# Attention steps interleaved with projection chains, in one layer of a hybrid decoder trunk

## The diff under test

Projection chains become units: a rope unit is two chains and three VectorE operations, a v unit one or two chains, a c-h-b unit three chains with the convolution behind them. Only the q, k and v units of the first sub-tile run ahead of the attention; the other 24 units form a list from which every attention step takes one and places its chains between the step's own pieces. They use two PSUM banks (6 and 7) in turn; the transposes get one bank (5) and the output of p·v one (4) where each had two. In the normalisation of p, ScalarE does one quarter, VectorE one and GpSimd two, where ScalarE and VectorE did two each. The sample attention takes the same step form, and its padded queries are copied by GpSimd alone. Units that are left over run after the attention. Cut diff:

```diff
...
-        ptx = [LT(bank[i].phys, bank[i].ap.bitcast(BF16).rearrange("p (a b) -> p a b", a=8), 0, 2, (8, 128)) for i in (6, 7)]
+        ptx = [LT(bank[i].phys, bank[i].ap.bitcast(BF16).rearrange("p (a b) -> p a b", a=8), 0, 2, (8, 128)) for i in (5,)]
...
             def mixer(g, norm, nxt):
...
+                W = {}
+                pick = dict(banks=bank[0:4], n=0, r=0)
+                def pbank():
+                    pick["n"] += 1
+                    return pick["banks"][(pick["n"] - 1) % len(pick["banks"])]
+                def slots():
+                    pick["r"] += 2
+                    return pick["r"] % 4, pick["r"] % 4 + 1
+                def get(*js):
+                    for j in js:
+                        if j not in W:
+                            W[j] = w1024(wmi[j])
+                def drop(*js):
+                    wfree(*[W.pop(j) for j in js])
+                def rope_unit(j, jp, s, dst, last, f32_out=None):
+                    n, st = s.n, {}
+                    def one():
+                        get(j, jp)
+                        st["a"] = pbank()
+                        st["r"] = slots()
+                        proj(W[j], s.c0, s.c1, st["a"])
+                    def two():
+                        st["b"] = pbank()
+                        proj(W[jp], s.c0, s.c1, st["b"])
+                        if last:
+                            drop(j, jp)
+                    def e1():
+                        tt(rp(st["r"][0], slice(0, n)), st["a"](slice(0, n)), cosT(slice(s.c0, s.c1)), ALU.mult)
+                    def e2():
+                        r0, r1 = st["r"]
+                        tt(rp(r1, slice(0, n)), st["b"](slice(0, n)), sinT(slice(s.c0, s.c1)), ALU.mult)
+                        tt(dst, rp(r0, slice(0, n)), rp(r1, slice(0, n)), ALU.add)
+                        if f32_out is not None:
+                            f32_out(r0, r1)
+                    return [one, two], [e1, e2]
...
+                def k_unit(s):
+                    return rope_unit(8, 9, s, kT(slice(128 + s.c0, 128 + s.c1)), s.idx == 2,
+                                     k_out(s) if g.i == 1 and s.idx == 2 else None)
+                def q_unit(j, s):
+                    return rope_unit(j, 4 + j, s, qT(j, slice(s.c0, s.c1)), s.idx == 2)
...
+                def chb_unit(i, s):
+                    n, st = s.n, {}
+                    ms = msubs[s.idx]
+                    def c_():
+                        get(11 + i, 15 + i, 19 + i)
+                        st["c"] = pbank()
+                        st["r"] = slots()
+                        proj(W[11 + i], s.c0, s.c1, st["c"])
+                    def h_():
+                        st["h"] = pbank()
+                        proj(W[15 + i], s.c0, s.c1, st["h"])
+                    def b_():
+                        st["b"] = pbank()
+                        proj(W[19 + i], ms.c0, ms.c1, st["b"])
+                        if s.idx == 2:
+                            drop(11 + i, 15 + i, 19 + i)
+                    def e1():
+                        copy(rp(st["r"][0], slice(0, n)), st["c"](slice(0, n)), eng="act")
+                    def e2():
+                        r0, r1 = st["r"]
                         for (c0, c1, typ) in parts(g, s):
                             r = slice(c0 - s.c0, c1 - s.c0)
                             dst = uT(i, slice(2 + c0, 2 + c1)) if typ == 'p' else usx(i, slice(32, 96))
-                            tt(dst, rp(0, r), B_(r), ALU.mult)
-                    wfree(wc, wh)
...
-                            r = slice(c0 - s.c0, c1 - s.c0)
-                            cvt = rp(1, r)
+                            tt(dst, rp(r0, r), st["h"](r), ALU.mult)
...
                                 u0, u1, u2 = (uT(i, slice(c0 + d, c1 + d)) for d in range(3))
                             else:
@@ -768,8 +833,73 @@
...
+                    def e3():
+                        r1 = st["r"][1]
+                        tt(gcv(i, slice(ms.c0, ms.c1)), rp(r1, slice(0, ms.n)), st["b"](slice(0, ms.n)), ALU.mult)
+                    return [c_, h_, b_], [e1, e2, e3]
+                if g.i == 1:
...
+                def qkv(s):
+                    return [k_unit(s)] + [q_unit(j, s) for j in range(4)] + [v_unit(s)]
+                q = Queue()
+                for ui, (chs, evs) in enumerate(qkv(subs[0])):
+                    chs[0]()
+                    if ui == 1:
+                        norm.rb(norm.subs[2])
+                        q.q += norm.hs(norm.subs[2])
+                    for ch in chs[1:]:
+                        ch()
+                    if ui == 0:
+                        norm.flush()
+                        norm.stat(norm.subs[2])
+                        preload(AF.Exp)
+                    q.pop(3)
+                    for ev in evs:
+                        ev()
+                    q.pop(3)
+                q.pop()
+                pick["banks"] = bank[6:8]
+                fill = qkv(subs[1]) + qkv(subs[2]) + [chb_unit(i, s) for i in range(4) for s in subs]
+                late = []
+                def step(first=None, second=None, evs_first=None, evs_second=None, third=None):
+                    for f in late:
+                        f()
+                    late.clear()
+                    chs, evs = fill.pop(0) if fill else ([], [])
+                    if chs:
+                        chs[0]()
+                    if first:
+                        first()
+                    if evs:
+                        evs[0]()
+                    if evs_first:
+                        evs_first()
+                    if second:
+                        second()
+                    if len(chs) > 1:
+                        chs[1]()
+                    if evs_second:
+                        evs_second()
+                    if len(evs) > 1:
+                        evs[1]()
+                    if third:
+                        third()
+                    if len(chs) > 2:
+                        chs[2]()
+                        late.append(evs[2])
+                attention(g, step, fill)
+                preload(AF.Sqrt)
+                while fill:
+                    step()
+                for f in late:
+                    f()
...
+            def attention(g, step, fill):
...
-                obs = {}
+                ob = bank[4]
...
                         o_, i_, sc_ = pn4(sl, hp), pb4(sl, hp), st4(sl, slice(12 + hp, 13 + hp))
-                        if hp % 2 == 0:
+                        if hp == 0:
                             act(o_, i_, AF.Copy, scale=sc_)
+                        elif hp == 2:
+                            ts(o_, i_, sc_, None, ALU.mult)
                         else:
-                            ts(o_, i_, sc_, None, ALU.mult)
+                            OP("pool", lambda e, o_=o_, i_=i_, sc_=sc_: e.tensor_scalar(out=o_.ap, in0=i_.ap, scalar1=sc_.ap, scalar2=None, op0=ALU.mult),
+                               [i_, sc_], [o_])
                 def trs(i):
-                    sl = i % 2
-                    px = ptx[sl]
                     for hp in range(4):
                         for hf in range(2):
-                            tr(px(4 * hf + hp), pn4(sl, hp, slice(hf * 128, hf * 128 + 128)), identb())
+                            tr(ptx[0](4 * hf + hp), pn4(i % 2, hp, slice(hf * 128, hf * 128 + 128)), identb())
...
-                    copy(pT4(sl), ptx[sl](), eng="dve")
...
                 def PV(i):
                     c0, nq, kvh, mi, v0, v1 = batches[i]
                     sl = i % 2
                     ph = (64 * kvh, 64 * kvh + 64)
-                    if kvh == 0:
-                        obs[c0] = o_bank()
-                    ob = obs[c0]
                     mm(ob(p=ph), Vtok(v0, slice(kvh * 64, kvh * 64 + 64)), pTf(sl, slice(0, 512)), True, False)
                     mm(ob(p=ph), Vtok(v1, slice(kvh * 64, kvh * 64 + 64)), pTf(sl, slice(512, 1024)), False, True)
...
                 for it in range(nb + 2):
                     a, b_, c_ = it, it - 1, it - 2
-                    if 0 <= c_ < nb:
-                        trs(c_)
-                        pT_copy(c_)
-                    if a < nb:
-                        S_mm(a)
-                    if 0 <= c_ < nb:
-                        PV(c_)
                     if 0 <= b_ < nb:
                         exps(b_)
-                    if 0 <= b_ < nb:
-                        den_pn(b_)
-                    if a < nb:
-                        max_min(a)
-                    if 0 <= c_ < nb:
-                        att_copy(c_)
+                    if 0 <= c_ - 1 < nb:
+                        att_copy(c_ - 1)
+                    def first():
+                        if 0 <= c_ < nb:
+                            trs(c_)
+                    def ev1():
+                        if 0 <= c_ < nb:
+                            pT_copy(c_)
+                    def second():
```

(196 more changed lines are left out.)

1 line of the change is left out of this document (removed).

## The computation

```python
q, k, v, gate_b, gate_c, hc = jnp.split(h @ mix_w_in[i], SPLITS, axis=-1)
q = rope(q.reshape(b, l, N_Q_HEADS, HEAD_DIM), pos)
k = rope(k.reshape(b, l, N_KV_HEADS, HEAD_DIM), pos)
v = v.reshape(b, l, N_KV_HEADS, HEAD_DIM)
att = swa_prompt(q, k, v, attn_sink[i])        # prompt: 128-row blocks, keys of the own and the previous block
att, k_keep, v_keep = swa_sample(q, k, v, past[0][i], past[1][i], attn_sink[i], pos)   # sample: cached keys + 4 new
u_ext = jnp.concatenate([conv_hist, gate_c * hc], axis=1)
conv = causal_dwconv(u_ext, conv_w[i], l)      # 3 taps
mix = jnp.concatenate([att, gate_b * conv], axis=-1) @ mix_w_out[i]
...
def sink_softmax(s, mask, sink):
    s = jnp.where(mask, s, -jnp.inf)
    sk = sink.astype(jnp.float32)[..., None, None]
    m = jnp.maximum(jnp.max(s, axis=-1, keepdims=True), sk)
    p = jnp.exp(s - m)
    return p / (jnp.sum(p, axis=-1, keepdims=True) + jnp.exp(sk - m))
```

## The kernel as it stood

| | |
|---|---|
| time, median of 3 runs | 2675.98 us (2674.7 to 2676.87) |
| time of the profiled execution | 2674.52 us |
| its span | 2672.9 us |
| granted TensorE clock, mean | 0.953 |
| PE busy | 2476.5 us (93%) |
| VectorE, ScalarE, GpSimd busy | 844.2, 615.2, 196.1 us |
| chain that ended last | PE 83%, DVE 8%, ACT 3%, issue 3%, DMA 2% |

### Its profile

One profiled execution on the slowest core, in us unless ns is written; L12 is line 12 of the kernel. 1 busy time (PEld: TensorE's weight loads), 2 busy tenths in 40 slices (PEclk: granted clock), 3 DMA queues, 4 the chain that ended last, 5 costly groups with the idle time before them and its releaser, 6 DMA issues.

```text
span 2672.9 us, 45089 instructions; the slowest of 8 cores (2667.9 to 2672.9 us)
## 1 busy us (share of the span) xinstructions
PE 2476.5 (93%) x16668; PEld 1569.0 (59%) x16668; DVE 844.2 (32%) x1788; ACT 615.2 (23%) x1474; POOL 196.1 (7%) x375
## 2 busy tenths in 40 slices
PE   4999997799999998999999999659999999979997
PEld 2556552366666665666666665236666666646664
DVE  2221435642222214321332143554221321262212
ACT  3111116221111112212231112612111112132111
POOL 0001110000100010001000111000000000000000
PEclk9999995799999999999999999569999999989998
DMA  9544440134434442245564455003443444323442
GB/s 210 88 64 66 60 69 1 24 64 77 77 62 80 73 71 48 48 77 77 109 149 73 68 88 76 3 9 60 74 73 61 76 72 71 57 46 66 70 66 68
DMA packets 72406, 184.98 MB, mean 69 GB/s; under 512 B 9376, under 2 KB 24032, under 8 KB 72160
## 3 DMA queue, kind: packets, MB, share of 16 engines
q0 software_dynamic: 53424, 157.18, 36.1%
q1 hardware_dynamic: 18768, 24.90, 3.5%
HBM read 329.25 MB, written 11.99 MB: 128 GB/s over the span
## 4 chain that ended last, share of the span: by engine, by line
PE 83%; DVE 8%; ACT 3%; issue 3%; DMA 2%; DVEq 0%; SPq 0%; ACTq 0%
PE ps_gupair L359 67%; PE ps_bk L359 16%; ACT sb_reg L407 2%; DMA sb_xs<-xin 2%; DVE sb_hT L380 2%; DVE sb_st L823 1%; DVE sb_rp L380 1%; DVE sb_reg L388 1%; DVE sb_ovl L375 1%; DVE sb_reg L380 0%; DVE sb_xs L380 0%; DVE sb_rp L388 0%; ACT sb_sqr L407 0%; DVEq L1206 0%; DVE sb_st L390 0%
## 5 line engine op out<-in xcount | busy, mean ns | idle before, releaser
L359 PE MATMUL ps_gupair<-sb_hT,sb_wring 128*128 128x384 bf16 (+4 forms) x9504 | 1477.9, 318 | 24.6 <-DVE sb_ovl L375 20.6
L359 PEld LDWEIGHTS ps_gupair<-sb_hT,sb_wring 128*128 128x128 bf16 x9504 | 930.7, 98 | 560.2 <-issue 45.2
L375 DVE TENSOR_TENSOR sb_ovl<-sb_rp,ps_gupair 128x384 bf16<-128x384 f32 (+5 forms) x580 | 305.1, 526 | 1019.4 <-PE ps_gupair L359 999.4
L407 ACT ACTIVATE sb_rp<-ps_gupair 128x384 f32<-128x384 f32 (+4 forms) x528 | 248.3, 471 | 1000.6 <-PE ps_gupair L359 998.4
L359 PE MATMUL ps_gupair<-sb_ovl,sb_wring 128*128 128x384 bf16 (+4 forms) x2304 | 382.7, 316 | 4.4 <-DVE sb_ucar L372 3.0
L359 PE MATMUL ps_bk<-sb_ovl,sb_wring 128*128 128x384 bf16 (+4 forms) x2304 | 383.6, 316 | 0.3 <-DVE sb_xs L375 0.2
L407 ACT ACTIVATE sb_sqr<-sb_xs 128x384 bf16<-128x384 f32 (+4 forms) x336 | 165.3, 503 | 741.1 <-DVE sb_xs L380 520.9
L359 PEld LDWEIGHTS ps_gupair<-sb_ovl,sb_wring 128*128 128x128 bf16 x2304 | 216.3, 98 | 117.7 <-issue 5.8
L359 PEld LDWEIGHTS ps_bk<-sb_ovl,sb_wring 128*128 128x128 bf16 x2304 | 217.1, 98 | 116.0 <-issue 3.5
L327 POOL DMA_DIRECT2D sb_wring<-wgu x176 | 93.0, 530 | 1568.8 <-PE ps_gupair L359 1357.2
L380 DVE SCALAR_TENSOR_TENSOR sb_hT<-sb_xs,sb_cst,ps_bk 128x384 bf16<-128x384 f32 (+4 forms) x280 | 145.1, 584 | 10.8 <-PE ps_bk L359 10.8
(11 more groups left out here) (102 smaller groups left out, 766.0 us busy)
## 6 DMA issues: line engine op xcount, KB each, us to landing
sb_wring<-wgu POOLq DMA_DIRECT2D x176, 512.0 KB, 6.2
sb_wring<-wd POOLq DMA_DIRECT2D x128, 352.0 KB, 5.1
sb_wring<-wmi POOLq DMA_DIRECT2D x46, 256.0 KB, 5.0
y_main<-sb_reg SPq DMA_DIRECT2D x4, 1536.0 KB, 13.1
sb_xs<-xin SPq DMA_DIRECT2D x3, 1536.0 KB, 40.0
sb_wring<-wmo POOLq DMA_DIRECT2D x16, 256.0 KB, 4.2
y_main<-sb_reg SPq DMA_DIRECT2D x2, 1024.0 KB, 8.5
sb_xs<-xin SPq DMA_DIRECT2D x4, 400.0 KB, 17.8
```

The lines of the kernel that those rows point to most:

```text
L359: OP("pe", lambda e: e.matmul(out.ap, lhsT=lhsT.ap, rhs=rhs.ap, start=start, stop=stop), [lhsT, rhs], [out])
L375: OP(eng, lambda e: e.tensor_tensor(out=out.ap, in0=a.ap, in1=b.ap, op=op), [a, b], [out])
L407: OP("act", lambda e: e.activation(out=out.ap, in_=in_.ap, func=func, **kw), rd, wr)
```

## On the chip

Faster: a run takes 4.0% less time than it did.

The changed kernel takes 2568.61 us, median of 4 runs (2567.54 to 2571.09); its time stands to that of the kernel before as 0.9601, 95% interval 0.9582 to 0.9619. The gain is about 107 us. The profiled execution took 2569.08 us, with a span of 2567.4 us. In some runs of these kernels the cores of one die were granted a lower clock and took longer; times and ratios here are medians of the other runs.

The account below looks back on a forecast made before the run. TensorE was taken to bound almost the whole kernel, except the mixer; 148 us of removable time, less 43 us of step idleness and a few microseconds for query copies, left a gain of about 103 us: 2573 us, range 2535 to 2622.

Parts of the forecast that it names:

- a circle of waits: Mixers' attention stretches: TensorE stands between the pieces of each batch, 4.95 us from one maximum to the next.
- An upper bound of 148 us: Three attention stretches: the time that would go if TensorE were never idle and kept its clock.
- about 1 us of idle time in each of 43 steps: Attention steps with chains: TensorE idleness expected to remain from in-order dependencies on four engines, 43 us in all.
- GpSimd's query copies: Sample attention: TensorE waits for these copies, a few microseconds.
- three stretches of 256 us: The attention stretches before the change, 256 us together, with TensorE work of 108 us as busy time multiplied by clock.
- The change adds almost no work: Whole change: it moves chains of 8 matmuls, about 1.25 us each at full clock, from dense stretches into attention gaps.
- one of four reasons: Attention steps: VectorE's maximum plus rope or convolution, ScalarE's exponentials, GpSimd's half normalisation, two PSUM banks for fills.
- steps of 11 us: Attention steps: slow GpSimd normalisation gives 11 us instead of about 6, 215 us more, about 2790 us; chance slower 0.06.
- The units in the steps keep the granted clock high: Attention steps: TensorE seldom pauses, so the clock, 0.66, 0.64 and 0.50 before, should stay high.

## Review

### Why the prediction was right

The forecast was 2573 us with a range of 2535 to 2622; 2568.61 us was measured.

The main cause of the gain: projection chains (8 matmuls of one weight tile over a sub-tile) that used to run in dense stretches of their own now run in gaps of the attention that cost little or nothing. With the chains taken out of the attention steps, and all else of the change kept, the kernel took 2686.1 us, 118 us more, and 0.4% more than the kernel before. With chains that nobody reads put into the empty steps it took 2674.0 us, 12 us less than with the steps empty. So the steps as a whole take two or three chains for less than nothing. The 105 us from there to the changed kernel are dense time that is no longer needed: from a group's first projection chain to its first maximum it takes 19.7 and 18.4 us in place of 95.0 and 90.9, 148 us less; 8 us of that come back in the batches, whose chains are now read, and 35 us behind them, where five units are left over.

**TensorE stands idle in the attention, in a circle of waits (maximum, exponentials, normalisation, transposes).** Right. In the two mixers it was idle for 99.4 us before and 41.7 us after.

**An upper bound of 148 us, less about 1 us of idle time in each of 43 steps and a few microseconds for GpSimd's query copies, makes a gain of 103 us.** Right in sum, but in part by luck. The bound was worked out for three stretches of 256 us, with TensorE's work taken as busy time multiplied by the granted clock. That product gave too little: for group 0's mixer before it is 158.80 x 0.80 = 127.0 us, while the same matmuls took 132.9 us at a clock of 1.00 in the kernel with the normalisation back on two engines. For both mixers the figures are about 248 and 272.7 us (the latter with a clock of 0.95 in group 1). On the other hand the bound left out the rest of the mixers. Over the whole mixers it is 421.4 less 272.7, or 148.7 us: the two errors happened to cancel. Of these 148.7 us the changed kernel left 41.7 us as idle time and 8.1 us as longer busy time (280.8 us in place of 272.7), and 99 us went. The idle time is near the 43 us and a few more that were allowed for, and the wait for the query copies is 5.4 us. It is not spread as assumed. Group 0 has 14.8 us in its mixer of 20 attention steps; group 1 has 26.8 us, of which 11.4 us are two waits of the sample attention (5.4 for the query copies, 6.0 for the transposed p). Nor did the sum hold the 4.9 us that were gained between the two mixers and 2.4 us behind the second; 3.0 us of the first are a wait of the output projection for a copy on VectorE, which is gone.

**The change adds almost no work.** Right for TensorE, whose instruction count is the same (16668), but not for GpSimd. Half of the normalisation moved to an engine that takes 1032 ns for a quarter that VectorE does in 353 and ScalarE in 508 ns, and two of them stand one after the other between the reciprocal and the transposes. With the normalisation back on two engines the kernel took 2548.4 us: this part of the change costs 20 us, and 32 us when the steps have no chains. The forecast named GpSimd's half as one of four reasons for the 1 us of idle time per step, and as the way to a time above the kernel before, with steps of 11 us; it gave it no price of its own. The steps with two chains measured 5.6 to 6.5 us, and 4.5 to 5.1 us without GpSimd; with three chains the two kernels are alike.

The Trainium skill, page "GPSIMD Engine Reference", section "Engine selection", advises VectorE for elementwise work and calls one-input operations on GpSimd roughly line-rate. The trace agrees with the advice and not with that rate for this operation (128x256, f32 in, bf16 out): 1032 ns against 353 ns, 2.9 times. At VectorE's 353 ns, GpSimd's two quarters would take 0.7 us in place of 2.1 (an estimate from these two durations), about as long as two quarters on VectorE; most of the 20 us should then not be there, which no run here shows.

**The units in the steps keep the granted clock high.** Right, and it was part of the sum: the mixers' clock went from 0.80 and 0.74 to 0.99 and 0.94, which took 41 us out of TensorE's busy time. But the clock alone is not the cause. With unread chains in the steps the clock in group 0's batches was 1.00 too, and the mean clock of the whole run 0.99 as in the changed kernel, and the kernel gained only 12 us over empty steps at 0.50. The Trainium skill, page "TensorE: Matmul & The Clock Gate", section "What's actually happening", says that the default state is throttled and that activity releases it; the trace agrees: 0.50 (1.2 GHz) where the empty steps leave TensorE idle between the pieces, 1.00 (2.4 GHz) with chains between them. If the clock were the whole cause, the unread chains would have brought most of the gain; they brought 22.8 us in the batches and gave 14.3 us of it back behind them, in the sample attention above all, where chains don't fit for nothing.

**Not separated.** An empty step is slower than before even without GpSimd, 5.63 against 4.95 us. The trace suggests the new order within a step as the reason: the maximum now stands ahead of the normalisation and waits 1.12 us for the scores, where before it followed the normalisation without a wait. But the single PSUM banks of the transposes and of p·v came with it, and neither was tried alone. The other parts, chains regrouped and the sample attention in steps, make up for it and more, with a net gain of about 22 us; how much each of them gives was not tried either.

### What to carry to other kernels

Where a latency-bound stretch has gaps on the engine that bounds the rest, fill them with independent pieces of work from the neighbouring dense stretches, in units of the size of a gap, and give them buffers of their own; to know whether there is room, put work that nobody reads into the gaps and time it. Look apart at stretches whose waits are of another kind: in the sample attention the extra chains were not free. An estimate by total work at full clock, plus about 1 us of idle time per step, was within 5 us here, though two errors in the bound cancelled; where a row at full clock has the same matmuls, take the work from it and not from busy time multiplied by the clock.

When work is spread over a third engine, price the operation on that engine and ask whether it lies on the circle that sets the step. Here it did wherever a step had fewer than three chains, and such a step became about 1 us longer; relieving VectorE and ScalarE brought nothing that a run shows.

### What the runs showed that was not expected

An attention step became shorter by having two more chains in it: 6.56 us with none, 5.59 us with two that nobody reads, all else of the change kept. The timeline of TensorE shows why: start us, us, instruction, first in the kernel with empty steps, then in the one with unread chains.

```profile
450.12 1.06 PE L359 MATMUL ps_gupair<-sb_maskb,sb_identb 128*128 128x512 bf16 x2
451.11 1.03 PE L359 MATMUL ps_gupair<-sb_kT,sb_ovl 64*128 64x256 bf16 x4
452.07 1.06 PE L359 MATMUL ps_bk<-sb_reg,sb_Vtok 128*64 128x512 bf16 x2
```

```profile
450.32 0.62 PE L359 MATMUL ps_bk<-sb_reg,sb_Vtok 128*64 128x512 bf16 x2
450.87 1.48 PE L359 MATMUL ps_bk<-sb_hT,sb_wring 128*128 128x384 bf16 x8
...
453.46 0.59 PE L359 MATMUL ps_gupair<-sb_maskb,sb_identb 128*128 128x512 bf16 x2
453.99 0.61 PE L359 MATMUL ps_gupair<-sb_kT,sb_ovl 64*128 64x256 bf16 x4
```

Mask, scores and p·v fell from 1.06, 1.03 and 1.06 to 0.59, 0.61 and 0.62 us. Mask and scores stand on the circle, between the transposes and the next maximum, and fell by 0.89 us together; the step fell by 0.97 us. The chains stand in time in which TensorE waited anyway: over the same 80 us it waited 29.0 us for the normalised p with empty steps and 5.5 us with the chains. With 840 more matmuls in all, the kernel was 12 us faster.
